# Four whole-row loads in place of nine column pieces at the head of a hybrid mixer layer on eight cores

## The chip, the cores and the metric

The kernel is one program on the eight cores of one Trainium2 chip. Every core has its own 256 of the 2048 tokens, and computes them with a lead-in of 192 tokens before them; no core waits for another. The time of a run is the device time of the slowest core, in microseconds (us).

## What is computed

One layer of a hybrid encoder trunk, in float32, with x of 1 x 2048 x 1024:

```
h = x @ w_in + b_in                      # (2048, 3584): columns q | f | i | pool | cq ck cv | z
A = gated linear recurrence (4 heads of 128), chunkwise: f = lb + (1-lb)*sigmoid(f), S_t = diag(f_t) S_(t-1) + (1-f_t) i_t
B = causal pooling with windows 2/4/8/16, a small linear map per group
C = attention over this chunk of 64 tokens and the one before, a learned sink in the denominator
y = (concat(A, B, C) * silu(z)) @ w_out + b_out
out = LayerNorm(2**0.25 * x + y)
```

The first thing that a core computes is the block of forget logits: 1024 input features, in eight k-tiles of 128, by 512 columns of `w_in` (four heads of 128), for its 448 tokens. Every later step of the recurrence hangs on them, and TensorE computes nothing else before.

## The kernel before

**Number format.** Each float32 operand is split in two parts of TensorE's fast type: `hi` is a copy with rounding (ScalarE), `lo = x - hi` the rest (VectorE). A product is three passes, hi*hi, lo*hi and hi*lo, summed in one PSUM bank. So an operand that has landed from memory goes through one instruction of ScalarE and then one of VectorE before all three passes can run.

**Weights.** The weights come as 34 units of 128 x 1024 values (512 KB), in the order of `UNITS` (line 54 on): F 0 to 3, the forget logits, I 0 to 3, the values, then the other projections, and at last O 0 to 7, the output. Four landing buffers `raw` hold units in turn; `w_hi` and `w_lo` have four slots each. Unit F p holds pair p of k-tiles: columns 0 to 511 are k-tile 2p, columns 512 to 1023 are k-tile 2p + 1. x comes transposed in four pairs of 128 x 896 (448 KB), laid out in the same way, into `landing`: 448 tokens of k-tile 2p, then 448 of k-tile 2p + 1.

**The first loads.** SyncE issues every load, in order, on one queue. Pairs 0 and 1 are cut in nine pieces, listed in `FIRST` (lines 79 and 80), each with a semaphore of its own (`first_in`, line 267):

```
w0[0:256]  x0[0:448]  w0[256:512]  w0[512:1024]  x0[448:896]  w1[0:512]  x1[0:448]  w1[512:1024]  x1[448:896]
```

They are issued at line 393. Then lines 394 to 396 issue w2, x2, w3, x3, each whole; then small parameters, and units 4 and 5. A load into a `raw` buffer waits until the unit that it held has been split (`load`, lines 383 to 388); the first that waits is unit 4, for `first_lo` of 4.

**The splits.** ScalarE walks `FIRST` (lines 782 to 789): for each piece it waits for its landing, makes the hi part, and counts `first_hi`. VectorE walks the same list (lines 1024 to 1035), makes the lo part, and counts `first_lo`. The last two pieces count into `w_hi`/`x_hi` and `w_lo`/`x_lo` instead. Pairs 2 and 3 are split by one instruction each for w and for x (lines 780, 793, 1019, 1040).

**TensorE.** Ahead of everything it runs eight products on a zeroed tile (`WARM_UP`, line 745). Then `forget_logits(0)` to `forget_logits(3)` (lines 461 to 502), 24 products each of 128 x 128 by 448 columns, at line 472. For pairs 0 and 1 they go k-tile by k-tile, pass by pass, over the four heads; k-tile 0 takes its passes in the order hi*hi, w_hi*x_lo, w_lo*x_hi, and its heads 0 and 1 start when w0[0:256] and x0[0:448] are rounded, heads 2 and 3 when w0[256:512] is. Pairs 2 and 3 wait for both lo parts of the pair at once (lines 466 and 467). After them TensorE goes through a fixed list of steps (`STEPS`, line 193 on): units I (line 534), the projections (line 519) with the steps of the recurrence and of the attention between them, and the output products (line 545).

Of the kernel before, what the change touches and what calls it, by code (L numbers as in the profile page):

```python
# [37 lines left out]
WIN = NEAR + OWN  # L38
# [37 lines left out]

OUT_CUTS = (0, 512, 1024)

FIRST = [("w", 0, slice(0, 256)), ("x", 0, slice(0, WIN)), ("w", 0, slice(256, 512)), ("w", 0, slice(512, 1024)), ("x", 0, slice(WIN, 2 * WIN)),
         ("w", 1, slice(0, 512)), ("x", 1, slice(0, WIN)), ("w", 1, slice(512, 1024)), ("x", 1, slice(WIN, 2 * WIN))]  # L80

FIRST_COUNTED = len(FIRST) - 2

RAWS, SLOTS = 4, 4
# [165 lines left out]
def trunk_kernel(nc, xt, xr, xfar, far_ok, w, params, consts, pool_w, b_i, b_out, ln_gain, ln_bias, out):  # L250
    with ExitStack() as ctx:
# [12 lines left out]
        sem = {name: ctx.enter_context(nc.semaphore(name)) for name in names}  # L264
        raw_in = [ctx.enter_context(nc.semaphore(f"raw_in{i}")) for i in range(RAWS)]
        x_raw_in = [ctx.enter_context(nc.semaphore(f"x_raw_in{j}")) for j in range(4)]
        first_in = [ctx.enter_context(nc.semaphore(f"first_in{i}")) for i in range(len(FIRST))]
        banks = [ctx.enter_context(nc.psum_tensor(f"bank{n}", [P, 512], F32)) for n in range(8)]

        raw = [sb(f"raw{i}", [P, 1024]) for i in range(RAWS)]  # L270
# [110 lines left out]
        @block.sync  # L381
        def _(sp):
            def load(n):
                if n == RAWS:
                    sp.wait_ge(sem["first_lo"], 4)
                elif n > RAWS:
                    sp.wait_ge(sem["w_lo"], n - RAWS)
                sp.dma_start(raw[n % RAWS][:], w[n]).then_inc(raw_in[n % RAWS], 16)


            for i, (kind, p, cols) in enumerate(FIRST):
                dst, src = (raw[p], w) if kind == "w" else (landing[:, p * 2 * WIN:(p + 1) * 2 * WIN], xt)
                sp.dma_start(dst[:, cols], src[p, :, cols]).then_inc(first_in[i], 16)  # L393
            for j in range(2, 4):
                load(j)
                sp.dma_start(landing[:, j * 2 * WIN:(j + 1) * 2 * WIN], xt[j]).then_inc(x_raw_in[j], 16)
            sp.dma_start(par[:], params).then_inc(sem["params_in"], 16)
            load(4)
            load(5)
            sp.dma_start(kc[:], consts).then_inc(sem["consts_in"], 16)  # L400
            load(6)
            sp.dma_start(v_bias[:], b_i.partition_broadcast(P)).then_inc(sem["b_i_in"], 16)
            to_near = sp.mark_branch_hint_location()
            for n in range(7, LOADS_BEFORE_BRANCH):
                load(n)

            def near_loads():
                for n in range(LOADS_BEFORE_BRANCH, N_UNITS - 3):
                    load(n)
                    if n == LOADS_BEFORE_BRANCH + 4:  # L410
                        sp.wait_ge(sem["dve_setup"], 1)
                        for g in range(4):
                            r = slice((g % 2) * HD, (g % 2) * HD + HD)
                            sp.dma_start(pw[r, g // 2, r], pool_w[g]).then_inc(sem["pool_in"], 16)


                sp.wait_ge(sem["prep_done"], A_HEADS)
                sp.wait_ge(sem["chunk_done"], 2 * (A_HEADS - 1))
                for r in range(ROWS):
                    sp.dma_start(rows[:, r, :], xr[r]).then_inc(sem["x_in"], 16)  # L420
                    if r == 0:
                        sp.dma_start(bout, b_out.partition_broadcast(P)).then_inc(sem["x_in"], 16)
                    load(N_UNITS - 3 + r)
                for dst, src in ((gain, ln_gain), (beta, ln_bias)):
                    sp.dma_start(dst, src.partition_broadcast(P)).then_inc(sem["rows_in"], 16)
                load(N_UNITS - 1)

            def far_loads():
                sp.sem_inc(sem["far_enter"], 1)
                sp.wait_ge(sem["far_enter"], 4)  # L430
                for fb in range(FAR_BLOCKS):
                    for h in range(A_HEADS):
                        i = fb * A_HEADS + h
                        if i:
                            sp.wait_ge(sem["far_sum"], i)
                        if h == 0:
                            for half in range(2):
                                sp.dma_start(far_x[:, 4 * half:4 * half + 4, :].rearrange("p k t -> p (k t)"),
                                             xfar[fb, half]).then_inc(sem["far_x_in"], 16)
                            sp.dma_start(far_mask, far_ok[fb]).then_inc(sem["far_x_in"], 16)  # L440
                        for kind, dst in (("F", far_wf), ("I", far_wi)):
                            for p in range(4):
                                src = w[AT[kind, p]].rearrange("p (k c) -> p k c", k=2)[:, :, h * P:h * P + P]
                                sp.dma_start(dst[:, 2 * p:2 * p + 2, :], src).then_inc(sem["far_w_in"], 16)
                sp.wait_ge(sem["far_leave"], 3)

            sp.wait_ge(sem["reach_known"], 1)
            two_ways(nc, sp, "sp", flag, to_near, near_loads, far_loads)
            for r in range(ROWS):
                for n, cols in enumerate(slice(*at) for at in zip(OUT_CUTS, OUT_CUTS[1:])):  # L450
                    sp.wait_ge(sem["row_done"], (len(OUT_CUTS) - 1) * r + n + 1)
                    sp.dma_start(out[r, :, cols], rows[:, r, cols]).then_inc(sem["out_landed"], 16)
            sp.wait_ge(sem["out_landed"], 16 * (len(OUT_CUTS) - 1) * ROWS)
# [6 lines left out]
        def _(pe):  # L460
            def forget_logits(p):

                n = AT["F", p]
                hi, lo = w_parts(n)
                if p > 1:
                    pe.wait_ge(sem["w_lo"], n)
                    pe.wait_ge(sem["x_lo"], p)

                def product(h, j, step):
                    c = slice(j * 512 + h * P, j * 512 + h * P + P)  # L470
                    wx, xx = ((hi, xt_hi), (lo, xt_hi), (hi, xt_lo))[step]
                    return nc.tensor.matmul(banks[f_banks[h]][:, 0:WIN], wx[:, c], xx[:, 2 * p + j, :],  # L472
                                            start=(p == 0 and j == 0 and step == 0), stop=(p == 3 and j == 1 and step == 2))

                def k_tile(j, steps):

                    for step in steps:
                        for h in range(A_HEADS):
                            if j == 0 and p == 0 and h in (0, 2):
                                pe.wait_ge(sem["first_lo" if step else "first_hi"], 2 if step == 2 else 2 + h // 2)  # L480
                            elif h == 0 and 2 * p + j < 3:
                                last = 5 if p == 0 else 7
                                pe.wait_ge(sem["first_lo" if step else "first_hi"], last - 1 if step == 1 else last)
                            elif h == 0:
                                if step < 2:
                                    pe.wait_ge(sem["w_lo" if step else "w_hi"], 1)
                                if step != 1:
                                    pe.wait_ge(sem["x_lo" if step else "x_hi"], 1)
                            mm = product(h, j, step)
                    return mm  # L490

                if p < 2:
                    mm = k_tile(0, (0, 1, 2) if p else (0, 2, 1))
                    mm = k_tile(1, (0, 1, 2))
                else:
                    for h in range(A_HEADS):
                        for j in range(2):
                            for step in range(3):
                                mm = product(h, j, step)
                        if p == 3 and h < A_HEADS - 1:  # L500
                            mm.then_inc(sem["f_logits"], 1)
                mm.then_inc(sem["unit_done"], 1)
# [262 lines left out]
        def _(act):  # L765
# [6 lines left out]
            act.preload_act_table_set("natural_log_exp_and_others")  # L772

            def split_high(n):
                act.wait_ge(raw_in[n % RAWS], 16 * (n // RAWS + (n % RAWS > 1)))
                if UNITS[n][0] == "O" and UNITS[n][1] >= 4:
                    act.wait_ge(sem["unit_done"], IN_UNITS)
                elif n >= SLOTS:
# [1 line left out]
                nc.scalar.activation(w_parts(n)[0], raw[n % RAWS][:], ACT.Copy).then_inc(sem["w_hi"], 1)  # L780

            for i, (kind, p, cols) in enumerate(FIRST):
                act.wait_ge(first_in[i], 16)
                if kind == "w":
                    dst, src = w_hi[p][:, cols], raw[p]
                else:
# [688 lines left out]
```

## Time and profile before

| | |
|---|---|
| median of 3 runs | 157.46 us (157.28 to 158.0) |
| the profiled execution, its own time | 157.31 us |
| its span on the slowest core (core 3) | 155.5 us |
| spans of all cores | 153.9 to 155.5 us |
| TensorE busy with matmuls | 144.0 us of 155.5 |
| VectorE, ScalarE busy | 123.2, 106.3 us |
| moved by DMA | 24.67 MB |

The span runs from a core's first instruction to its last; the profiled execution's own time is 1.8 us more than the longest span. PE is TensorE's matmul side, PEld its weight loads, DVE VectorE, ACT ScalarE, SPq the queue of SyncE, which issues the DMAs. A line of a view of order in time reads: start, duration, engine, line of the kernel, operation, output tile <- input tiles, how many instructions were merged, and in brackets how long the engine had been idle before and what ended that.

### The profile page before, as it was taken

The numbers are of one execution on the slowest core, as the hardware profiler recorded it, in microseconds if no ns is written. First come the engines' busy times: TensorE is split into PE (matmuls) and PEld (weight loads), VectorE is DVE, ScalarE is ACT, GpSimd is POOL, SyncE is SP. The second block draws the span as 40 slices with busy tenths as digits, with TensorE's granted clock in tenths as the row PEclk, the third lists the DMA queues.
The fourth block names the chain that finished last, engine by engine and source line by source line (L and its number), as shares of the span: only waits on it lengthen the run. The fifth ranks groups of instructions, "written<-read, shape, count | busy, mean of one in ns | idle before, by whom it ended". The sixth has DMA issues, their size and how long they took to land.

```text
span 155.5 us, 2673 instructions; the slowest of 8 cores (153.9 to 155.5 us)
## 1 busy us (share of the span) xinstructions
PE 144.0 (93%) x941; PEld 130.1 (84%) x941; DVE 123.2 (79%) x297; ACT 106.3 (68%) x250; POOL 0.7 (0%) x5
## 2 busy tenths in 40 slices
PE   6399999999999999999999999999999999999900
PEld 2289799777777999999999999999999988789900
DVE  2256594439998799689979699899997999969993
ACT  4355573999995874768987569789999899420110
POOL 1000000000000000000000000000000000000000
PEclk9959999999999999999999999999999999999995
DMA  4799998960832006974436430303484999900033
GB/s 94 207 286 316 316 331 177 283 220 9 253 57 91 4 0 212 260 215 139 135 121 171 136 122 13 135 8 131 135 275 142 291 335 189 230 35 0 0 137 135
DMA packets 8258, 24.67 MB, mean 159 GB/s; under 512 B 1328, under 2 KB 2096, under 8 KB 8240
## 3 DMA queue, kind: packets, MB, share of 16 engines
q1 hardware_dynamic: 8240, 24.45, 53.4%
q8 instruction: 8, 0.13, 0.3%
q14 instruction: 10, 0.08, 0.3%
HBM read 23.40 MB, written 1.05 MB: 157 GB/s over the span
## 4 chain that ended last, share of the span: by engine, by line
PE 71%; DMA 10%; DVE 9%; SPq 3%; issue 3%; ACT 2%; DVEq 0%
PE bank L519 35%; PE bank L534 14%; DMA landing<-xt 7%; PE bank L472 7%; DMA raw<-w 4%; PE bank L672 3%; SPq L393 3%; PE bank L545 2%; PE bank L668 2%; DVE stats L1362 2%; DVE prep L1359 2%; DVE prep L1401 1%; PE bank L698 1%; PE bank L592 1%; PE bank L697 1%
## 5 line engine op out<-in xcount | busy, mean ns | idle before, releaser
L519 PE MATMUL bank<-xt_hi,w_hi 128*128 128x256 f32 (+2 forms) x144 | 42.6, 296 | 0.0
L519 PE MATMUL bank<-xt_hi,w_lo 128*128 128x256 f32 (+2 forms) x144 | 41.2, 286 | 0.0
L519 PE MATMUL bank<-xt_lo,w_hi 128*128 128x256 f32 (+2 forms) x144 | 41.2, 286 | 0.0
L1019 DVE TENSOR_TENSOR w_lo<-raw,w_hi 128x1024 fp32r<-128x1024 f32 x28 | 33.9, 1218 | 6.1 <-ACT w_hi L780 5.7
L780 ACT ACTIVATE w_hi<-raw 128x1024 fp32r<-128x1024 f32 x28 | 29.5, 1054 | 12.2 <-PE bank L519 7.5
L519 PEld LDWEIGHTS bank<-xt_hi,w_hi 128*128 128x128 f32 x144 | 27.4, 190 | 0.5 <-issue 0.3
L519 PEld LDWEIGHTS bank<-xt_lo,w_hi 128*128 128x128 f32 x144 | 27.4, 191 | 0.1
L519 PEld LDWEIGHTS bank<-xt_hi,w_lo 128*128 128x128 f32 x144 | 27.4, 190 | 0.0
L472 PE MATMUL bank<-xt_hi,w_hi 128*128 128x448 f32 x32 | 10.3, 383 | 2.6 <-ACT xt_hi L789 2.4
L534 PE MATMUL bank<-w_hi,xt_hi 128*96 128x512 f32 (+1 forms) x32 | 12.7, 396 | 0.0
L534 PE MATMUL bank<-w_lo,xt_hi 128*96 128x512 f32 (+1 forms) x32 | 12.6, 392 | 0.0
L534 PE MATMUL bank<-w_hi,xt_lo 128*96 128x512 f32 (+1 forms) x32 | 12.5, 390 | 0.0
L472 PE MATMUL bank<-xt_lo,w_hi 128*128 128x448 f32 x32 | 10.5, 393 | 0.0
L472 PE MATMUL bank<-xt_hi,w_lo 128*128 128x448 f32 x32 | 10.4, 390 | 0.0
L472 PEld LDWEIGHTS bank<-xt_hi,w_hi 128*128 128x128 f32 x32 | 6.1, 193 | 4.1 <-ACT xt_hi L789 3.0
L982 ACT ACTIVATE rstd<-mv,eps 128x1 f32<-128x1 f32 x2 | 0.6, 295 | 11.0 <-DVE mv L1385 11.0
L545 PE MATMUL bank<-xt_lo,mix_hi 128*128 128x256 f32 (+1 forms) x24 | 7.6, 318 | 0.0
L545 PE MATMUL bank<-xt_hi,mix_lo 128*128 128x256 f32 (+1 forms) x24 | 7.6, 318 | 0.0
L545 PE MATMUL bank<-xt_hi,mix_hi 128*128 128x256 f32 (+1 forms) x24 | 7.6, 318 | 0.0
L472 PEld LDWEIGHTS bank<-xt_lo,w_hi 128*128 128x128 f32 x32 | 6.6, 206 | 0.6
L472 PEld LDWEIGHTS bank<-xt_hi,w_lo 128*128 128x128 f32 x32 | 6.6, 206 | 0.6
L534 PEld LDWEIGHTS bank<-w_lo,xt_hi 128*96 128x96 f32 (+1 forms) x32 | 5.6, 174 | 1.8
(162 smaller groups left out, 305.5 us busy)
## 6 DMA issues: line engine op xcount, KB each, us to landing
raw<-w SPq DMA_DIRECT2D x32, 512.0 KB, 5.1
prep<-xr SPq DMA_DIRECT2D x2, 512.0 KB, 7.3
out<-prep SPq DMA_DIRECT2D x4, 256.0 KB, 2.6
landing<-xt SPq DMA_DIRECT2D x4, 224.0 KB, 6.6
landing<-xt SPq DMA_DIRECT2D x2, 448.0 KB, 11.2
raw<-w SPq DMA_DIRECT2D x3, 256.0 KB, 6.7
kc<-consts SPq DMA_DIRECT2D x1, 755.0 KB, 11.2
decay<-b_out SPq DMA_DIRECT2D x1, 512.0 KB, 7.9
```

The lines of the kernel that those rows point to most:

```text
L393: sp.dma_start(dst[:, cols], src[p, :, cols]).then_inc(first_in[i], 16)
L472: return nc.tensor.matmul(banks[f_banks[h]][:, 0:WIN], wx[:, c], xx[:, 2 * p + j, :], start=(p == 0 and j == 0 and step == 0), stop=(p == ...
L519: mm = nc.tensor.matmul(o, wx[:, c], xx[:, kt, toks], start=(kt == 0 and step == 0), stop=(kt == KT - 1 and step == 2))
L534: mm = nc.tensor.matmul(banks[2 + t][0:ENDS[t] - STARTS[t], :], xx[:, 2 * p + j, toks], wx[:, j * 512:j * 512 + 512], start=(p == 0 and j ...
L545: mm = nc.tensor.matmul(banks[2 + 2 * half + r + cols.start // 256][:, 0:cols.stop - cols.start], mx[:, 2 * p + j, r * P:r * P + P], wx[:, ...
L592: mm = nc.tensor.matmul(banks[7][:, h * P:h * P + P], kn[0:NEAR_CHUNK, h, c * P:c * P + P], v_nat[0:NEAR_CHUNK, c, h * P:h * P + P], start ...
L668: nc.tensor.matmul(sc[:, 0:P + 64], hb["k8"][:, t], hb["q8"][:, c, 0:P + 64], start=True, stop=True)
L672: mm = nc.tensor.matmul(sc[:, P + 64 * n:P + 64 * n + 64], level[:, t], upper, start=True, stop=True)
L780: nc.scalar.activation(w_parts(n)[0], raw[n % RAWS][:], ACT.Copy).then_inc(sem["w_hi"], 1)
L1019: nc.vector.tensor_tensor(lo, raw[n % RAWS][:], hi.bitcast(F32), ALU.subtract).then_inc(sem["w_lo"], 1)
L1359: nc.vector.tensor_tensor(row, banks[bank][:, 0:n], row, ALU.add).then_inc(sem["y_taken"], 1)
L1362: nc.vector.bn_stats(stats[:, r, c // STATS, :], rows[:, r, c:c + STATS]).then_inc(sem["dve_step"], counted())
```

## The change

Pairs 0 and 1 are loaded as whole rows: the loop that issued w2, x2, w3, x3 now issues w0, x0, w1, x1 as well, and the nine pieces and their semaphores are gone. `FIRST` is now a list of what is rounded, in eight parts, one for each k-tile of w and of x: w0[0:512], x0[0:448], w0[512:1024], x0[448:896], and the same for pair 1. The rounding of a part waits for the whole row's transfer. The first k-tile loses its own order of passes and its start with half the heads: every k-tile now runs hi*hi, w_lo*x_hi, w_hi*x_lo over all four heads. The number of products is the same.

```diff
-FIRST = [("w", 0, slice(0, 256)), ("x", 0, slice(0, WIN)), ("w", 0, slice(256, 512)), ("w", 0, slice(512, 1024)), ("x", 0, slice(WIN, 2 * WIN)),
-         ("w", 1, slice(0, 512)), ("x", 1, slice(0, WIN)), ("w", 1, slice(512, 1024)), ("x", 1, slice(WIN, 2 * WIN))]
+FIRST = [(kind, p, slice(j * n, j * n + n)) for p in range(2) for j in range(2) for kind, n in (("w", 512), ("x", WIN))]
 FIRST_COUNTED = len(FIRST) - 2
...
                 if n == RAWS:
-                    sp.wait_ge(sem["first_lo"], 4)
+                    sp.wait_ge(sem["first_lo"], 3)
...
-            for i, (kind, p, cols) in enumerate(FIRST):
-                dst, src = (raw[p], w) if kind == "w" else (landing[:, p * 2 * WIN:(p + 1) * 2 * WIN], xt)
-                sp.dma_start(dst[:, cols], src[p, :, cols]).then_inc(first_in[i], 16)
-            for j in range(2, 4):
+            for j in range(4):
                 load(j)
                 sp.dma_start(landing[:, j * 2 * WIN:(j + 1) * 2 * WIN], xt[j]).then_inc(x_raw_in[j], 16)
...
-                def k_tile(j, steps):
-                    for step in steps:
-                        for h in range(A_HEADS):
-                            if j == 0 and p == 0 and h in (0, 2):
-                                pe.wait_ge(sem["first_lo" if step else "first_hi"], 2 if step == 2 else 2 + h // 2)
-                            elif h == 0 and 2 * p + j < 3:
-                                last = 5 if p == 0 else 7
-                                pe.wait_ge(sem["first_lo" if step else "first_hi"], last - 1 if step == 1 else last)
-                            elif h == 0:
-                                if step < 2:
-                                    pe.wait_ge(sem["w_lo" if step else "w_hi"], 1)
-                                if step != 1:
-                                    pe.wait_ge(sem["x_lo" if step else "x_hi"], 1)
-                            mm = product(h, j, step)
+                def k_tile(j):
+                    for step in range(3):
+                        last = 2 * (2 * p + j) + 2
+                        if last <= FIRST_COUNTED:
+                            pe.wait_ge(sem["first_lo" if step else "first_hi"], last - 1 if step == 1 else last)
+                        else:
+                            if step < 2:
+                                pe.wait_ge(sem["w_lo" if step else "w_hi"], 1)
+                            if step != 1:
+                                pe.wait_ge(sem["x_lo" if step else "x_hi"], 1)
+                        for h in range(A_HEADS):
+                            mm = product(h, j, step)
...
             for i, (kind, p, cols) in enumerate(FIRST):
-                act.wait_ge(first_in[i], 16)
+                act.wait_ge(raw_in[p] if kind == "w" else x_raw_in[p], 16)
```

## Rows read from the trace of the kernel before

**Rows 1.** The chain of waits, core 3, first 40 us: start, us, what.

```profile
0.73 0.39 SPq L393
...
6.00 10.55 DMA landing<-xt
16.57 0.96 ACT xt_hi L793
17.55 1.10 DVE xt_lo L1040
18.79 10.15 PE bank L472 x48
```

**Rows 2.** Order in time: the first forget-logit products of core 3.

```profile
6.37 0.58 ACT L789 ACTIVATE xt_hi<-landing 128x448 fp32r<-128x448 f32 x1 [3.04 <-DMA landing<-xt]
...
6.99 1.37 PE L472 MATMUL bank<-xt_hi,w_hi 128*128 128x448 f32 x4 [2.38 <-ACT xt_hi L789]
...
8.16 1.70 PE L472 MATMUL bank<-xt_lo,w_hi 128*128 128x448 f32 x4
...
9.66 1.59 PE L472 MATMUL bank<-xt_hi,w_lo 128*128 128x448 f32 x4
...
11.09 0.97 PE L472 MATMUL bank<-xt_hi,w_hi 128*128 128x448 f32 x4
...
17.57 0.98 PE L472 MATMUL bank<-xt_lo,w_hi 128*128 128x448 f32 x4
18.79 0.44 PE L472 MATMUL bank<-xt_hi,w_hi 128*128 128x448 f32 x1 [0.24 <-DVE xt_lo L1040]
```

**Rows 3.** Order in time: first unit I product and last product, cores 3 and 7.

```profile
28.78 0.40 PE L534 MATMUL bank<-w_hi,xt_hi 128*96 128x512 f32 x1
147.66 0.28 PE L545 MATMUL bank<-xt_hi,mix_lo 128*128 128x256 f32 x1
27.61 0.40 PE L534 MATMUL bank<-w_hi,xt_hi 128*96 128x512 f32 x1
146.51 0.28 PE L545 MATMUL bank<-xt_hi,mix_lo 128*128 128x256 f32 x1
```

**Rows 4.** Order in time: pair 0's start, end of pair 1, start of pair 2, core 0.

```profile
5.42 1.86 PE L472 MATMUL bank<-xt_hi,w_hi 128*128 128x448 f32 x4 [0.51 <-ACT xt_hi L789]
...
16.97 0.99 PE L472 MATMUL bank<-xt_lo,w_hi 128*128 128x448 f32 x4
17.98 0.44 PE L472 MATMUL bank<-xt_hi,w_hi 128*128 128x448 f32 x1
```

**Rows 5.** Stretches of core 3: busy time of each engine, PEclk, DMA share, GB/s.

```profile
0.00:5.00 5.00, 3.30 (x8) 1.04 (x8) 0.98 (x5) 1.70 (x2) 0.73 (x5) 1.00 0.39 101
5.00:10.00 5.00, 3.01 (x9) 2.71 (x10) 2.28 (x4) 2.29 (x5) 0.00 (x0) 0.76 0.96 259
10.00:15.00 5.00, 5.00 (x24) 4.59 (x23) 2.91 (x5) 3.29 (x5) 0.00 (x0) 0.90 1.01 308
15.00:20.00 5.00, 4.76 (x24) 4.10 (x23) 3.08 (x3) 2.55 (x3) 0.00 (x0) 1.00 0.98 317
```

**Rows 6.** DMA issues, core 3: in 40 to 45 us, and at 117.5 us.

```profile
raw<-w SPq DMA_DIRECT2D x1, 512.0 KB, 4.0
prep<-xr SPq DMA_DIRECT2D x1, 512.0 KB, 5.1
```

**Rows 7.** Time to landing of the one load issued in 43 to 46 us, core 7.

```profile
DMA to landing us min/median/max: 3.2/3.2/3.2
```

**Rows 8.** Order in time: pieces landed: core 3 w0, x0, x1; core 1 w0, x0.

```profile
7.40 0.63 ACT L789 ACTIVATE w_hi<-raw 128x512 fp32r<-128x512 f32 x1 [0.15 <-DMA raw<-w]
8.34 0.58 ACT L789 ACTIVATE xt_hi<-landing 128x448 fp32r<-128x448 f32 x1 [0.31 <-DMA landing<-xt]
...
12.36 0.58 ACT L789 ACTIVATE xt_hi<-landing 128x448 fp32r<-128x448 f32 x1
10.06 0.63 ACT L789 ACTIVATE w_hi<-raw 128x512 fp32r<-128x512 f32 x1 [3.81 <-DMA raw<-w]
10.62 0.58 ACT L789 ACTIVATE xt_hi<-landing 128x448 fp32r<-128x448 f32 x1
```

**Rows 9.** Order in time: unit 4's rounding on core 3.

```profile
20.71 1.06 ACT L780 ACTIVATE w_hi<-raw 128x1024 fp32r<-128x1024 f32 x1 [0.29 <-DMA raw<-w]
```

## What the change was predicted to do

> **What bounds the kernel now.** I read the chain of waits first. On core 3, the slowest, it runs from the SyncE issues through the landing of x2, its rounding (0.96 us) and its subtraction (1.10 us) to the products of pair 2 at 18.79 us, and from there it is TensorE, 48 products in 10.15 us and then unit I [rows 1]. Next I asked how far what follows moves with them. From the first product of unit I to the last output product takes 147.66 - 28.78 = 118.88 us on core 3 and 146.51 - 27.61 = 118.90 us on core 7, which starts 1.17 us sooner [rows 3]; in the order-in-time views of the other six cores it was 118.9 too. So everything behind the forget logits is a block of fixed length, and the change can act through one number only: the time S at which pair 2 starts, on the core where it is latest. Now S is 18.79 us [rows 2].
>
> Two things compete for S. One is the landing of x2 plus 2.2 us (16.57 to 18.79). The other is TensorE's own row of products: it starts at 6.99 us with x0's first half rounded, and would have been ready for pair 2 at 17.57 + 0.81 = 18.38 us, 0.81 being the step between groups of four at full clock (0.98 less the overlap of one product's end) [rows 2]. TensorE waited 0.24 us for the subtraction. So both chains end within half a microsecond of each other, on core 3; on core 0 the products end at 16.97 + 0.83 = 17.80 us and pair 2 starts at 17.98 [rows 4]. So x2 landing sooner can win at most 0.4 us on core 3; more than that must come from a first product that starts sooner, and a first product that starts later costs nearly all of its delay.
>
> **The start of the products.** This is the one term that the change moves directly. Before, TensorE needs w0[0:256] and x0[0:448], 352 KB. After, it needs w0 and x0 whole, 512 + 448 = 960 KB, because a rounding waits for the whole row. The first issue is at 0.73 us [rows 1], the second some 0.45 us later in both kernels, so the issue is not what sets the landing. The trace of before has no whole row at this place; I bound it.
>
> From below: a single 512 KB load in mid-kernel, whole rows too, lands 3.2 us after its issue on core 7 [rows 7]. That puts w0 at 3.9 us; x0's 459 KB (decimal) at 317 GB/s, the best stretch [rows 5], take 1.45 us more: 5.4 us.
>
> From above: the same bytes as before, with other pieces running beside them. On core 3 the last piece of pair 0 was ready at 8.34 us, on core 1 not until at most 10.62 us, its w0[512:1024] at 10.06 us [rows 8].
>
> Between: the isolated load of core 3 takes 4.0 us, and the first of the burst of rows at 117.5 us takes 5.1 us [rows 6], so w0 lands at 4.7 to 5.8 us; I take 5.3, half way, as a load that has a queue behind it but nothing ahead. x0 then moves at the 259 GB/s of 5 to 10 us [rows 5], 1.8 us: 7.1 us. Rounding x0's first half takes 0.58 us and the start of the product 0.04 [rows 2]: the first product at 7.7 us instead of 6.99, 0.7 us later. The first part of w0 is rounded while x0 is on its way (128 x 512, 0.63 us [rows 8]) and costs nothing; were w0 to land last, its 0.63 us would be added to the path.
>
> **The length of the product chain.** The 48 products of pairs 0 and 1 take 12 x 0.81 = 9.7 us at full clock. Core 3 needed 18.38 - 6.99 = 11.4 us, core 0 17.80 - 5.42 = 12.4 us [rows 2, 4]. The difference is the clock: four products took 9.66 - 8.16 = 1.50 us before about 11 us and 0.81 us after [rows 2], which are the two levels, 1.2 and 2.4 GHz, and the granted clock is 0.76 in 5 to 10 us and 0.90 in 10 to 15 [rows 5]. So a chain has 1.7 us (core 3) to 2.7 us (core 0) of slow clock in it. Core 3 began it at full clock, fell soon after its 2.38 us of idleness, and rose again near 11 us. After the change the idleness between the zero products and the first real one grows by 0.7 us, so I expect no chain to be spared; I take 2.2 us, half way between the two, so 11.9 us. The zero products are the same eight.
>
> The Trainium skill says (TensorE: Matmul & The Clock Gate, What's actually happening) that "the default state is throttled, and activity releases the throttle". By that rule a later start moves the release as well, and the chain is not shortened by starting late; the fall and rise on core 3 agree. If the trace's cheapest chain (11.4) held instead, the sum below would be 0.5 us less.
>
> **What else moves, at no cost.** VectorE subtracts eight parts where it did nine, and ScalarE rounds eight: w0[0:512] as one part of 0.63 us [rows 8], off the path as long as w0 lands before x0. With w0 and x0 whole, k-tile 1 is ready 1.2 us after k-tile 0, while k-tile 0's twelve products take 4.5 us at the slow clock, so no wait can stand between them. The new order of passes needs w0's lo part after 1.5 us of hi*hi products, and VectorE has it long before x0 lands. Pair 1 needs 1920 KB landed by 7.7 + 24 products, some 14 us; before, its last part was rounded from 12.36 us [rows 8]. SyncE issues five DMAs fewer, each some 0.4 us, so x2's issue comes at about 3 us and not 6.0 [rows 1]. Its landing is set by bytes ahead of it, 2.95 MB; at 16.57 us or sooner it frees S at 18.79 at the latest, and the product chain, 19.6, ends behind it. Unit 4's load waits for the subtraction of w0's second part, about 1.5 us after the first product where it was earlier; queued behind that wait are unit 5, the constants and unit 6. Unit 4 was rounded at 20.71 us [rows 9], with its first product at 28.78 [rows 3]: 7 us of cover.
>
> **The sum.** S = 7.7 + 11.9 = 19.6 us against 18.79: 0.8 us later. The span becomes 155.5 + 0.8 = 156.3; 1.8 us lie around it (157.31 - 155.5), so 158.1 for an execution like the profiled one, and the median of the runs is 0.15 above that one: 158.3 us.
>
> **Rivals.** First, whole rows are quicker from the start (faster). What speaks for it: the first 5 us move 101 GB/s, the first stretches have the shortest pieces (1 KB and 1.75 KB a row), and later stretches with whole rows reach 308 to 317 [rows 5]. Against it: in 5 to 10 us pieces of 1.75 and 2 KB already move 259, and an isolated load of whole rows also needs 3.2 to 4.0 us for 512 KB [rows 6, 7]. If it holds, x0 lands at 5.4 us, the first product starts at 6.0, and S = 6.0 + 11.9 = 17.9, 0.9 us sooner: 156.6 us. It decides from a first product at 18.79 - 11.9 = 6.9 us downward, so from x0's landing at 6.3 us. The Trainium skill has a rule that points this way (DMA: Bandwidth & Descriptors, Rules for kernel authors): many small transfers should be coalesced into large ones, and full bandwidth wants all 128 partitions and 1 MiB or more in a DMA. In this kernel it would act as the mechanism just priced.
>
> Second, the start of the kernel is slow whatever the size of a piece. For it: the low rate of the first 5 us [rows 5], and a core such as core 1 whose 736 KB had not landed before 10.06 us [rows 8]. Against: those bytes shared the engines with pair 1's. With core 3's own 8.34 us the first product is at 8.9 and S = 20.8, 2.0 us later: 159.5 us. With core 1's 10.62 it is 11.2, and with the short chain of 11.4 us S = 22.6, 3.8 us later: 161.3 us.
>
> Third, the change does nothing to the time: a start at 6.9 us or so cancels against the end of the wait for x2, S stays within 0.4 us of 18.79, and the time within 157.1 to 157.9. It needs x0 about 0.8 us sooner than I take it.
>
> **How the numbers follow.** A measurement of this kernel can tell about 0.5% from no change, 0.8 us, so below 156.67 is faster and above 158.25 slower. My forecast (158.3, its own range 157.7 to 159.0) has 0.42, faster arrival (156.6, range 156.1 to 157.3) 0.18, slow start (159.5 to 161.3) 0.22, no effect 0.18. Faster takes 0.13 of the second and 0.01 of the rest; slower takes all of the slow start and 0.27 of the forecast, 0.49; the remaining 0.37 is the same. The range reaches from 156.6, the price of whole rows at their quickest, to 160.4, half way into the slow start's span.
>
> **What would show it.** In the profile after: the first product at line 472's place on the slowest core at about 7.7 us (right), under 6.9 (first rival), over 8.5 (second). Products in groups of four at 1.5 us until after 10 us. Pair 2 starting with no wait for a subtraction on the slowest core, as the product chain ends last. From unit I's first product to the last product 118.9 us still; if that length changes, the whole argument is wrong, since the loads behind would then have mattered.

## The result: 3 us slower, with a later first product on every core

| | before | changed |
|---|---|---|
| median of 10 runs each | 157.40 us | 160.51 us |
| range | 156.17 to 158.62 | 159.43 to 161.92 |
| ratio of the times | | 1.0197, 95% interval 1.0152 to 1.0242 |
| spans of the cores in the profiled execution | 153.9 to 155.5 | 152.7 to 159.6 |

The forecast was 158.3 us, with a range to 160.4. The direction was right; the forecast rise was 0.8 us and the measured one 3.1 us, and the time lies just outside the range. A second measurement of the same kernel, below, gave 1.0162 (1.0123 to 1.0202). In some executions of several of the kernels, the one before among them, the granted clock of two or more cores falls to about 0.82 for good and the time is 172 to 176 us, and every ratio leaves such executions out.

The spans of the changed kernel's eight cores, from the list of cores, show at once that this is not a constant added to all: core 5 ends sooner than any core before, core 1 is 4.1 us over the slowest.

```profile
...
core 1: 159.6 us, clock 0.982
core 2: 154.4 us, clock 0.987
core 3: 157.4 us, clock 0.989
core 4: 157.0 us, clock 0.989
core 5: 152.7 us, clock 0.987
...
```

The chain of waits of core 1, its first 40 us (start, us, what), answers to [rows 1]. It has lost the landing of x2. It now runs through the landing of x0, the first rounding, and then TensorE's 96 forget-logit products without a wait:

```profile
1.18 6.80 DMA landing<-xt
...
8.01 0.58 ACT xt_hi L782
8.59 0.04 issue
8.63 22.39 PE bank L467 x96
31.03 8.97 PE bank L527 x39
```

The order in time on core 1 shows the two terms of the sum, as [rows 2] did before: what the first product waits for, and how fast the products run.

```profile
6.02 0.63 ACT L782 ACTIVATE w_hi<-raw 128x512 fp32r<-128x512 f32 x1 [4.01 <-DMA raw<-w]
...
8.01 0.58 ACT L782 ACTIVATE xt_hi<-landing 128x448 fp32r<-128x448 f32 x1 [1.35 <-DMA landing<-xt]
...
8.63 1.86 PE L467 MATMUL bank<-xt_hi,w_hi 128*128 128x448 f32 x4 [3.72 <-ACT xt_hi L782]
...
10.29 1.70 PE L467 MATMUL bank<-xt_hi,w_lo 128*128 128x448 f32 x4
...
11.79 1.70 PE L467 MATMUL bank<-xt_lo,w_hi 128*128 128x448 f32 x4
...
13.28 1.22 PE L467 MATMUL bank<-xt_hi,w_hi 128*128 128x448 f32 x4
...
14.34 0.99 PE L467 MATMUL bank<-xt_hi,w_lo 128*128 128x448 f32 x4
...
20.95 0.37 PE L467 MATMUL bank<-xt_hi,w_hi 128*128 128x448 f32 x1
```

TensorE sits idle for 3.72 us, then starts with 12 products and more at the 1.2 GHz pace: 1.50 us for four (10.29 to 11.79), against 0.83 from 14.34 on. Pair 2, which needs x2, starts at 20.95 us with nothing in brackets: x2 has long been there. On core 5 the same code runs at the fast pace from the start:

```profile
7.12 1.08 PE L467 MATMUL bank<-xt_hi,w_hi 128*128 128x448 f32 x4 [2.21 <-ACT xt_hi L782]
...
8.03 0.97 PE L467 MATMUL bank<-xt_hi,w_lo 128*128 128x448 f32 x4
...
8.84 0.97 PE L467 MATMUL bank<-xt_lo,w_hi 128*128 128x448 f32 x4
...
16.95 0.36 PE L467 MATMUL bank<-xt_hi,w_hi 128*128 128x448 f32 x1
```

Its 48 products take 16.95 - 7.12 = 9.83 us, those of core 1 12.32 us. So a core's start of pair 2 is its x0 landing plus a chain that is 9.8 us or up to 12.6 us by what the clock does, and both differ from core to core.

The means over the eight cores say where the change acts. The first product moves from 6.06 to 8.02 us, 1.97 us later. The chain shrinks from 12.26 to 11.67 us: before, five cores waited inside it, 4.4 us in all or 0.55 on average, and after the change none does. Pair 2 so starts at 19.69 us in place of 18.31, and the spans grow from 154.6 to 156.4 us. What is left of the chain without those waits, the slow clock in it, is 11.7 us in both.

**Where the 4.1 us between the slowest cores went** (core 3 before, core 1 after): pair 2 starts 20.95 - 18.79 = 2.16 us later, of which the first product is 8.63 - 6.99 = 1.64 and the chain 12.32 - 11.80 = 0.52. From pair 2 to unit I it is 0.07 less. Then 1.2 us go in the output products, and 0.8 us behind the last of them. The first of these is new; the second is in part what differed from core to core already (7.0 to 8.0 us before, in the column "behind" below, and 8.6 here). This is where TensorE waits on core 1:

```profile
142.52 0.39 PE L538 MATMUL bank<-xt_hi,mix_lo 128*128 128x512 f32 x1
...
143.83 0.50 PE L538 MATMUL bank<-xt_hi,mix_hi 128*128 128x512 f32 x1 [0.92 <-DVE xt_lo L1012]
```

It waits there for the last unit of weights. The chain of waits of core 1 has that load at

```profile
132.76 1.15 DVE w_lo L1012
133.93 7.51 DMA raw<-w
141.46 1.07 ACT xt_hi L773
```

and the chain before, on core 3, had the same load at

```profile
130.68 1.14 DVE w_lo L1019
131.84 5.62 DMA raw<-w
137.48 1.07 ACT xt_hi L780
```

On the other cores of the changed kernel the block from unit I's first product to the last product is 118.87 to 118.90 us, as in [rows 3], but for core 7 with 119.13.

### The profile page after: what moved, and what is told of

Same layout as the page of the kernel before. It is cut to its first block, busy times and chain, and to the rows that moved or that the text cites. A ratio compares the mean times of both kernels' runs of the same rounds, so it can differ in the third digit from the quotient of the medians.

```text
span 159.6 us, 2666 instructions; the slowest of 8 cores (152.7 to 159.6 us)
## 1 busy us (share of the span) xinstructions
PE 145.3 (91%) x941; PEld 130.8 (82%) x941; DVE 123.1 (77%) x296; ACT 106.2 (67%) x249; POOL 0.7 (0%) x5
## 4 chain that ended last, share of the span: by engine, by line
PE 76%; DMA 9%; DVE 8%; issue 2%; ACT 2%; DVEq 0%; SPq 0%
PE bank L512 34%; PE bank L467 14%; PE bank L527 14%; DMA raw<-w 5%; DMA landing<-xt 4%; PE bank L665 3%; PE bank L538 2%; PE bank L661 2%; DVE stats L1355 2%; DVE prep L1352 2%; DVE prep L1394 1%; PE bank L585 1%; PE bank L691 1%; PE bank L690 1%; DVE prep L1388 1%
## 5 line engine op out<-in xcount | busy, mean ns | idle before, releaser
L512 PEld LDWEIGHTS bank<-xt_hi,w_hi 128*128 128x128 f32 x144 | 27.4, 191 | 0.5 <-issue 0.3
L512 PEld LDWEIGHTS bank<-xt_hi,w_lo 128*128 128x128 f32 x144 | 27.4, 190 | 0.0
L467 PE MATMUL bank<-xt_hi,w_hi 128*128 128x448 f32 x32 | 10.9, 408 | 3.7 <-ACT xt_hi L782 3.7
L527 PE MATMUL bank<-w_hi,xt_hi 128*96 128x512 f32 (+1 forms) x32 | 12.7, 396 | 0.0
L527 PE MATMUL bank<-w_lo,xt_hi 128*96 128x512 f32 (+1 forms) x32 | 12.6, 392 | 0.0
L527 PE MATMUL bank<-w_hi,xt_lo 128*96 128x512 f32 (+1 forms) x32 | 12.5, 390 | 0.0
L467 PEld LDWEIGHTS bank<-xt_hi,w_hi 128*128 128x128 f32 x32 | 6.8, 216 | 5.3 <-ACT xt_hi L782 4.6
L773 ACT ACTIVATE xt_hi<-raw 128x1024 fp32r<-128x1024 f32 x4 | 4.2, 1058 | 5.2 <-DMA raw<-w 5.2
L1012 DVE TENSOR_TENSOR xt_lo<-raw,xt_hi 128x1024 fp32r<-128x1024 f32 x4 | 4.9, 1223 | 3.3 <-ACT xt_hi L773 3.3
## 6 DMA issues: line engine op xcount, KB each, us to landing
prep<-xr SPq DMA_DIRECT2D x2, 512.0 KB, 11.2
b<-ln_gain SPq DMA_DIRECT2D x1, 512.0 KB, 10.9
```

The costliest lines, as they stand in the source:

```text
L512: mm = nc.tensor.matmul(o, wx[:, c], xx[:, kt, toks], start=(kt == 0 and step == 0), stop=(kt == KT - 1 and step == 2))
L527: mm = nc.tensor.matmul(banks[2 + t][0:ENDS[t] - STARTS[t], :], xx[:, 2 * p + j, toks], wx[:, j * 512:j * 512 + 512], start=(p == 0 and j ...
L1012: nc.vector.tensor_tensor(lo, raw[n % RAWS][:], hi.bitcast(F32), ALU.subtract).then_inc(sem["w_lo"], 1)
```

## The experiments

"First product", "pair 2", "chain" (from the one to the other) and "behind" (from the last product to the end of the span) are read from the order in time on the eight cores of each profile, "behind" with the span as it is printed, to 0.1 us. Ratios are to the kernel before on the same chip, with 95% intervals. Behind them stand seven runs of e3 and of e8, eight of e10, four of e1, e2, e4 and e11, and three of e9. The experiments ran on three chips: e1 to e4 on one, e5 to e8 on another, e9 to e11 on the third.

In the expectations theory A is that the later first product makes the cost. They name times on the level of 157.40 us, where the kernel before took 156.8, 156.7 and 156.8 us on these chips. Put on that level by their ratios, e1 comes to 159.6 us, e2 to 159.3, e3 to 158.0, e4 to 160.1, e8 to 157.8 and e11 to 160.0. So e8 and e11 lie within their theory A; e1, e2 and e4 fall 0.1 to 0.4 us short of its range, and e3 lies 0.4 us above its own.

| kernel | first product | chain | pair 2 starts | behind | slowest span | ratio |
|---|---|---|---|---|---|---|
| before | 5.34 to 7.07 | 11.4 to 13.1 | 17.62 to 18.79 | 7.0 to 8.0 | 155.5 | |
| changed | 7.12 to 8.70 | 9.8 to 12.6 | 16.95 to 21.12 | 7.1 to 8.7 | 159.6 | 1.0197 |
| e1 rows only | 7.04 to 9.09 | 11.2 to 12.6 | 18.38 to 21.46 | 7.1 to 9.0 | 157.9 | 1.0142 (1.0084 to 1.0199) |
| e2 pair 0 as rows | 6.89 to 8.73 | 11.4 to 12.7 | 18.28 to 21.38 | 6.9 to 8.2 | 157.5 | 1.0120 (1.0050 to 1.0190) |
| e3 pair 1 as rows | 4.56 to 6.66 | 11.5 to 13.9 | 17.59 to 19.43 | 7.5 to 8.2 | 156.1 | 1.0038 (0.9990 to 1.0086) |
| e4 late start | 9.08 to 10.21 | 11.2 to 12.5 | 20.52 to 22.38 | 6.8 to 7.5 | 158.1 | 1.0172 (1.0111 to 1.0232) |
| e8 halves | 4.83 to 6.49 | 10.9 to 13.1 | 16.18 to 18.50 | 7.0 to 8.0 | 154.7 | 1.0027 (0.9992 to 1.0061) |
| e9 changed, end moved | 6.64 to 8.74 | 9.8 to 12.6 | 16.47 to 21.35 | 7.0 to 8.6 | 157.8 | 1.0215 (1.0170 to 1.0260) |
| e10 halves, end moved | 5.09 to 7.07 | 9.8 to 13.3 | 16.36 to 19.45 | 7.0 to 9.2 | 156.8 | 1.0085 (1.0052 to 1.0119) |
| e11 changed, again | 6.66 to 8.86 | 11.3 to 12.5 | 18.41 to 21.28 | 7.0 to 8.8 | 157.4 | 1.0162 (1.0123 to 1.0202) |

### Which part of the change costs

e1 takes the kernel before and merges only the transfers; rounding parts and passes stay:

```diff
+LANDED = (0, 1, 0, 0, 1, 5, 6, 5, 6)
...
             for i, (kind, p, cols) in enumerate(FIRST):
+                if LANDED[i] != i:
+                    continue
+                cols = slice(0, 1024 if kind == "w" else 2 * WIN) if p in (0, 1) else cols
...
-                act.wait_ge(first_in[i], 16)
+                act.wait_ge(first_in[LANDED[i]], 16)
```

> Only the transfers of pairs 0 and 1 are whole rows; the nine parts in which they are rounded, and TensorE's order of passes with its start after w0[0:256], are as before. Theory A (the later first product): w0 and x0 whole are still awaited, so the first product is at 7 to 8.7 us, pair 2 starts near 20 to 21 us on the slowest core, and the time is that of the changed kernel, 160.5 us within 0.8. Theory B (the new order of parts and passes costs, not the transfers): as the kernel before, 157.4. Theory C (the loads at the end collide, by chance or because the cores are further apart): the time follows the landing of the last weight load and not the start of pair 2.

Measured: 1.0142, a median of 159.39 us, first products at 7.04 to 9.09 us. The transfers alone bring a cost that cannot be told from the whole one; theory B, by which the time would not move, falls. Whether the new passes add a few tenths of a per cent is below what these intervals tell apart.

e2 does it for pair 0 alone (`LANDED = (0, 1, 0, 0, 1, 5, 6, 7, 8)`, `p in (0,)`):

> Only pair 0 is loaded as whole rows, pair 1 in its four pieces as before. Theory A: the whole cost, 160.5 within 0.8, as only pair 0 stands ahead of the first product. A rival that puts the cost on pair 1 or on the mere number of transfers: half of it or none, 157.4 to 159.

e3 for pair 1 alone (`LANDED = (0, 1, 2, 3, 4, 5, 6, 5, 6)`, `p in (1,)`):

> Pair 0 in five pieces as before, pair 1 as two whole rows. Theory A: no cost, 157.0 to 157.6, first products at 5.3 to 7.1 us as before; if x2 lands sooner for it, the cores that waited for x2 win up to 0.3 us. The rival of the run before: 159 or more.

Measured: 1.0120 and 1.0038. With pair 0 as rows, first products and pair 2 are where e1 has them (8.73 and 21.38 us at the latest); with pair 1 as rows, the first product stays early (6.66 us at the latest), and pair 2 starts at 19.43 us at the latest. Pair 0 carries the later start. The times are less sharp: e3's interval reaches from no cost to less than half of 1.0197, and e2's, from a quarter of it to nearly all.

### Is it the wait, or the shape of the transfers?

e4 leaves the nine transfers alone and makes TensorE wait until pair 0 has landed:

```diff
-                                pe.wait_ge(sem["first_lo" if step else "first_hi"], 2 if step == 2 else 2 + h // 2)
+                                pe.wait_ge(sem["first_lo" if step else "first_hi"], (2 if step == 2 else 2 + h // 2) if step else 5)
```

> All nine transfers as before; only TensorE's first product waits until all of pair 0 is rounded to hi. Theory A: that wait alone brings the cost, and more of it, as the pieces of pair 0 were all there at 7.7 to 10.6 us only: first product at 8.3 to 11.2 us, pair 2 at 20.5 to 23, time 160.5 to 162.5. If the transfers' shape is the cause by itself: 157.4.

Measured: 1.0172. The wait by itself brings a cost that cannot be told from that of the change. Core 4, its slowest, shows the same picture as core 1 of the changed kernel, with pieces in place of rows:

```profile
9.26 0.58 ACT L789 ACTIVATE xt_hi<-landing 128x448 fp32r<-128x448 f32 x1 [0.69 <-DMA landing<-xt]
...
9.89 1.86 PE L472 MATMUL bank<-xt_hi,w_hi 128*128 128x448 f32 x4 [4.98 <-ACT xt_hi L789]
...
11.55 1.70 PE L472 MATMUL bank<-xt_lo,w_hi 128*128 128x448 f32 x4
```

The pieces of pair 0 are all there only at 8.5 to 9.6 us (first products at 9.08 to 10.21, less 0.6 of rounding), the whole rows at 6.5 to 8.1. So whole rows do arrive sooner, by some 1.5 us (the first products average 8.02 us in the changed kernel and 9.51 in e4); what they cost is that nothing can start on a part of them. The issue may have its share in that: the row x0 is issued at 1.18 us, the last of the five pieces at 2.59 us here, and no run holds the two apart.

e8 goes between: pair 0 in four pieces, one for each k-tile of w and of x, and pair 1 whole, with the rounding parts and passes of the changed kernel. The first product then needs 480 KB, between 352 and 960.

```diff
-            for j in range(4):
+            for i, (kind, p, cols) in enumerate(FIRST[:4]):
+                dst, src = (raw[0], w) if kind == "w" else (landing[:, 0:2 * WIN], xt)
+                sp.dma_start(dst[:, cols], src[0, :, cols]).then_inc(half_in[i], 16)
+            for j in range(1, 4):
```

> Pair 0 in four pieces, one for each k-tile of w and x, pair 1 whole, the changed kernel's parts and passes. The first product needs 480 KB, between 352 before and 960 after. Theory A (bytes ahead of the first product set its start): first products at 5.8 to 7.5 us, time 157.4 to 158.3. A rival in which whole rows as such are slow to start, or the new order of passes costs: over 159.

Measured: 1.0027 (0.9992 to 1.0061), not told from the kernel before. First products are back at 4.83 to 6.49 us, and no core starts pair 2 after 18.50. This uses the changed kernel's parts and passes, so e8 also clears them, to within the 0.6% of its interval. It misses theory A in one point: with 480 KB awaited the first product comes at 5.67 us on average, no later than the 6.06 us of the kernel before with 352 KB. So bytes alone do not set the start between these two; they show between 480 and 960 KB. Its core 0 shows the price of the whole row in pair 1, 0.75 us of waiting for x1. The wait goes into its chain of 13.08 us, and pair 2 still starts there at 18.50 us, within the latest start before, 18.79:

```profile
5.43 1.86 PE L471 MATMUL bank<-xt_hi,w_hi 128*128 128x448 f32 x4 [0.52 <-ACT xt_hi L786]
...
13.54 1.07 PE L471 MATMUL bank<-xt_hi,w_hi 128*128 128x448 f32 x4 [0.75 <-ACT xt_hi L786]
```

### The clock

e5 is the changed kernel with `WARM_UP = 18`, so that TensorE is busy with zero products until x0 is there.

> The changed kernel with 18 zero products ahead of the first real one in place of 8, so that TensorE is busy until x0 has landed (they end at about 6.7 to 8.5 us). Theory A with the clock in it (a third of the cost is the slow clock that follows the idleness): the 48 products of pairs 0 and 1 take about 9.8 to 10.5 us on every core, as on core 5 of the changed kernel, in place of 11.1 to 12.6; pair 2 starts at 18 to 19 us and the time falls by about 2 us, to 158 to 158.7. If the clock is not it: 160.5.

In every run of this kernel the granted clock fell on some cores and stayed down; so its time (a median of 174.52 us) tells nothing of the start. In the profile four cores are spared, and these can be read. The list of cores, in part:

```profile
core 0: 154.4 us, clock 0.991
core 1: 156.2 us, clock 0.981
core 2: 173.0 us, clock 0.822
core 3: 172.5 us, clock 0.817
core 4: 154.5 us, clock 0.992
core 5: 154.1 us, clock 0.992
```

On cores 0, 1, 4 and 5 the first product comes at 8.40, 8.25, 8.03 and 7.38 us, no sooner than in the changed kernel, but the chain is 9.83, 9.83, 10.02 and 10.03 us. Core 0:

```profile
8.40 1.07 PE L467 MATMUL bank<-xt_hi,w_hi 128*128 128x448 f32 x4 [1.31 <-ACT xt_hi L782]
...
9.31 0.98 PE L467 MATMUL bank<-xt_hi,w_lo 128*128 128x448 f32 x4
...
18.23 0.36 PE L467 MATMUL bank<-xt_hi,w_hi 128*128 128x448 f32 x1
```

Pair 2 starts there at 17.4 to 18.2 us and the spans are 154.1 to 156.2 us. So of the chains of the changed kernel's seven other cores, 11.13 to 12.61 us, 1.3 to 2.8 us is the clock. Theory A is borne out for the chain, on four cores of one profile, and not as a time of the kernel. That a third of the change's cost is the clock is not shown: the kernel before has the slow clock in its chains too.

e6 is the kernel before with 12 zero products, e7 is e3 with 12.

> The kernel before with 12 zero products. Theory A with the clock in it: the chain of 48 products shortens too, but pair 2 cannot start before x2 has landed, been rounded and subtracted, at 17.6 to 18.8 us, so 156.7 to 157.5, hardly any gain. If the first product's time alone counts: 157.4 or up to 0.5 more on the cores where the zero products end after x0 has landed.

> Pair 0 in five pieces, pair 1 as whole rows, 12 zero products: the early start, whole rows where nothing waits for their halves, and the clock kept up. Theory A: x2 lands sooner than before the change, and the products' chain is 10 to 11 us, so pair 2 starts at 16.5 to 18.3: 156.2 to 157.0, a little under the kernel before. If pair 0's pieces land late in some core (9 to 10 us), that core waits there and the time stays at 157.4.

Both showed the same fall of the clock, e6 in all of its runs and e7 in seven of eight (medians 173.52 and 174.05 us), so neither answers its question as a time; the one other run of e7 took 157.58. On the cores without the fall in e6, pair 2 started at 16.87 to 17.86 us where it was 17.62 to 18.79. They are inconclusive.

### The end

e9 issues `ln_gain` and `ln_bias` ahead of unit 32's load, in the changed kernel, and e10 in e8:

```diff
+                    if r == 1:
+                        for dst, src in ((gain, ln_gain), (beta, ln_bias)):
+                            sp.dma_start(dst, src.partition_broadcast(P)).then_inc(sem["rows_in"], 16)
                     load(N_UNITS - 3 + r)
-                for dst, src in ((gain, ln_gain), (beta, ln_bias)):
-                    sp.dma_start(dst, src.partition_broadcast(P)).then_inc(sem["rows_in"], 16)
```

> The changed kernel with the loads of ln_gain and ln_bias (1 MB written) issued ahead of the last weight loads but one, so that unit 33's load has less in front of it. In the changed kernel the slowest core lost 1.2 us to that load before its last products and 0.8 us behind them. Theory C (a part of the cost is this collision at the end): the slowest cores lose it, and the time is 158.5 to 159.8. If the start alone makes the cost: 160.5 less what the kernel before would win too, at most 0.5.

> Pair 0 in k-tile halves and pair 1 whole, with the same move of the two loads at the end. If unit 33's load ends the chain on every core, it lands 1 to 2 us sooner, and the time is 155.3 to 156.2, under the kernel before. If the move only changes which load is late (unit 32 then waits behind them): 156.9 or more.

Measured: 1.0215 and 1.0085. No gain: e9 is not under the changed kernel on the same chip (e11, 1.0162), and misses what theory C asked, and e10's ratio is 0.6% above e8's on another chip. The load that is late has only changed: the chain of waits of e9, core 3, has unit 32's, queued behind the two broadcasts:

```profile
125.00 12.41 DMA raw<-w
```

So the lateness at the end is not cured by this order, these two runs do not tell what it costs, and why the last load took 7.51 us on core 1 and 5.62 before stays open.

e11 is the changed kernel again.

> The changed kernel again, for a second set of eight cores beside the runs of this chip. Theory A: on every core the span follows the start of pair 2, this follows the first product (7 to 8.8 us) plus a chain of 9.8 to 12.6 us, and the slowest core is one where a late landing and a long stretch of slow clock meet: first product near 8.5 and chain near 12.4. 160.5 within 0.8.

Measured: 159.14 us, 1.0162. The latest pair 2 is again where a late landing (8.86 us) meets a long chain (12.42): 21.28 us, core 7. But its span is 157.0, and core 0, with pair 2 at 20.12, has 157.4, as 8.5 us lie behind its last product and 7.1 behind core 7's. Over its four runs the cores' spans average 155.89 us and the slowest 157.35; for the kernel before, on the same chip in its 13 runs without a fall of the clock, 153.92 and 154.88. So the mean core loses 2.0 us and the slowest 2.5.

## Why the prediction was wrong in size

**The bound.** Right for the larger part. One number, the start of pair 2, carries 1.4 of the 1.8 us that the mean span gains, and in e1, e2 and e4, where it starts late, the time is longer too. The block behind it was 118.9 us on 53 of the 56 cores of the profiles of before and of e1, e2, e3, e4, e8 and e11; the other three had 119.07, 119.07 and 119.50. That it is fixed on every core was too strong: on core 1 of the changed kernel it was 120.09, in e10 it was 119.00 to 120.88 on four cores, and what lies behind the last product differs by 1.5 us from core to core. The prediction put 0 for both and had no bound for them. That is 2.0 of the 4.1 us between the two profiled executions, a term that was missing, and it is the less certain part: e4 has the latest products of all and the shortest end, 6.8 to 7.5 us.

**The start of the products.** Right in mechanism, mis-sized: 7.7 us forecast, 8.63 on the slowest core (8.70 on core 3, and 8.86 in e11). w0 landed at 4.1 to 6.0 us on the eight cores, around the 5.3 that I took. x0 came 2.0 us after w0 on core 1, 2.6 on core 3 (5.48 to 8.07) and up to 3.4 on core 0, where I took 1.8 from a rate of 259 GB/s.

**The chain.** 11.9 us forecast, as the middle of 11.4 and 12.4; 12.3 to 12.6 on four of the eight cores. That the later start takes the slow clock along held on seven cores; core 5 was spared, against "no chain to be spared".

**The step that failed** is the size of the sum for the slowest core, in three terms. The first product (7.7, measured 8.63 us) and the chain (11.9, measured 12.32) were taken at a middle value, and the end, from unit I on, was put at no change where the profiled execution has 2.0 us. As a middle value S = 19.6 us was right: the eight cores average 19.69. But it was set against 18.79, the slowest core before. The time is a maximum over eight cores, each with its own landing and its own clock. Before, early cores were held back: cores 4, 5 and 7, with first products at 5.3 to 5.5 us, waited 0.3 to 0.9 us for x2 at pair 2, and core 5 another 1.9 us for the second half of x0. Core 5's two waits, and core 4's:

```profile
10.32 1.08 PE L472 MATMUL bank<-xt_hi,w_hi 128*128 128x448 f32 x4 [1.86 <-ACT xt_hi L789]
...
18.17 0.44 PE L472 MATMUL bank<-xt_hi,w_hi 128*128 128x448 f32 x1 [0.29 <-DVE xt_lo L1040]
18.62 0.44 PE L472 MATMUL bank<-xt_hi,w_hi 128*128 128x448 f32 x1 [0.86 <-DVE xt_lo L1040]
```

So a spread of 1.7 us in the first product was one of 1.2 us in pair 2. The waits did not do all of it: among the cores that waited for neither, the latest (2 and 6, 7.07 and 6.72 us) had chains of 11.4 and 11.5 us, the earliest (0, 5.42 us) one of 12.6. After the change x0 is whole and x2 lands well ahead; core 1 rounds x2 nearly 6 us before it needs it:

```profile
15.24 0.95 ACT L786 ACTIVATE xt_hi<-landing 128x896 fp32r<-128x896 f32 x1 [1.10 <-DMA landing<-xt]
```

The waits are gone, on cores 1, 3 and 4 a late landing meets a long chain, and there are 4.2 us between the first and the last pair 2. With core 1's own 8.63 and 12.32 the sum of the prediction gives 18.79 to 20.95, so 159.6 us in place of 158.3, and the rest is the end.

**The rivals.** "Whole rows are quicker" was true of the rate and wrong about the time. In the first 5 us the eight cores move 140 to 200 GB/s, where they had 84 to 152 before. The stretches of core 1 (columns as in [rows 5]) begin with the least of these, 140:

```profile
0.00:5.00 5.00, 3.60 (x8) 1.04 (x8) 0.56 (x4) 1.28 (x1) 0.73 (x5) 1.00 0.52 140
5.00:10.00 5.00, 1.37 (x4) 1.25 (x5) 2.08 (x4) 2.62 (x5) 0.00 (x0) 1.00 0.86 260
```

But x0 landed at 8.0 us there and not by the 6.3 from which this rival decides; 960 KB at a better rate took longer than 352 KB at a worse one. The Trainium skill's advice to coalesce small transfers (DMA: Bandwidth & Descriptors, Rules for kernel authors) agrees with the rate in this trace; what it would have given, 156.6 us, did not come, since here the first product had to wait for the coalesced bytes. "The start is slow whatever the pieces" gave S = 20.8 us and 159.5, close to core 1's 20.95, for a reason half right: the rows arrived 1.5 us sooner than the pieces of e4, but still late. "No effect" fell.

**The tests named.** The first product over 8.5 us was named as the second rival's sign, and it came. Groups of four at 1.5 us past 10 us: seen on all cores but 5. Pair 2 with no wait on the slowest core: seen. "From unit I's first product to the last product 118.9 us still" was to be the sign on which the whole argument stands: it held on six cores and failed on core 7 (119.13) and on the slowest, core 1 (120.09), where a load behind did matter, as that test said. The argument does not fall with it, since e1, e2 and e4 bring later products and a longer time with 118.9 us on all but two of their 24 cores; but it is not the whole of the time. One granted too much to the view: PEclk reads 1.00 in 5 to 10 us of core 1, where the products run at half the pace, while it read 0.76 on core 3 before [rows 5]. The durations of the products tell the level; that column did not on every core.

## What to carry to other kernels

A split load at the head of a kernel is worth what it lets the first engine start on. Here 960 KB ahead of the first product cost some 2 us against 352 KB, at a better rate, and 480 KB cost nothing that shows, so count the bytes first, and then look at the trace for where they begin to cost. Two pieces a row were enough here (e8), and what the second pair needs of them is too small to be told from nothing (e3). When a wait for a common event goes away, ask what spread it was hiding: on several cores the time follows the slowest, so a forecast needs the late end of each landing and of the clock beside their middles, and a bound for what was assumed fixed.

## What the hardware showed that was not expected

More zero products ahead of the first real one went together with a fall of the clock that lasts. It is no effect of the change: the kernel before shows it in 6 of its 18 runs on the chip of e5 to e8, and e8 in 4 of 11. With 12 or 18 zero products in place of 8 (e5 to e7) it came in 18 of 19 runs. That the zero products bring it was not tested apart from their number. Core 2 of e5, TensorE's busy time and count, granted clock, DMA share and GB/s:

```profile
0.00:10.00 10.00, 8.49 (x26) 1.00 0.76 215
10.00:20.00 10.00, 10.00 (x47) 0.86 0.98 315
20.00:60.00 40.00, 40.00 (x177) 0.81 0.41 124
```

The fall comes between 10 and 20 us and stays: from unit I's first product to the last it is 135.6 us on the four cores, 118.9 on three of the others and 119.8 on core 1. The Trainium skill describes such a level, 13/16 of the full clock, as a peak-current limit that takes a whole die once three of its cores run dense matmuls (TensorE: Matmul & The Clock Gate, Seeing it yourself). The level agrees, 0.81. The extent does not: in e5 it took cores 2, 3, 6 and 7, two of each die, and left their neighbours at 0.98 to 0.99. Nor did dense products on all cores bring it by themselves: in 46 of the 56 runs of the kernel before no core fell.
